# Two attention stages take their heads in pairs, and the second one's projection gets more raw buffers

### What does this kernel compute?

```python
def _neighbourhood_attention(q, k, v, k_ctx, v_ctx, rpb):
...
        s_lat = jnp.einsum('bqhd,bkhd->bhqk', q_row, k_blk).astype(jnp.float32) * scale + bias
        s_lat = jnp.where(col_ok, s_lat, -jnp.inf)
        s_ctx = jnp.einsum('bqhd,bchd->bhqc', q_row, k_ctx).astype(jnp.float32) * scale
        p = jax.nn.softmax(jnp.concatenate([s_lat, s_ctx], axis=-1), axis=-1).astype(v.dtype)
        return (jnp.einsum('bhqk,bkhd->bqhd', p[..., :nk], v_blk)
                + jnp.einsum('bhqc,bchd->bqhd', p[..., nk:], v_ctx))
...
def _mixer_gqa(xn, cn, w_in, w_out, q_g, k_g, cos, sin, need_ctx):
...
    k_all = jnp.concatenate([k, kc], axis=1)
    v_all = jnp.concatenate([v, vc], axis=1)
...
    o = lax.map(lambda qq: _attend(qq, k_all, v_all), qb)
    y = jnp.moveaxis(o, 0, 1).reshape(b, n, GQA_Q) @ w_out
```

### Which lines change?

In both attentions the heads go in pairs: unit 2n is of the even head, unit 2n+1 of the odd head, for the same queries, and their score matmuls alternate between partitions 0 to 63 and 64 to 127. In the first attention the bias has a buffer for each head of a pair, the masked bias is waited for mask by mask, and the transposes go two by two. The second attention is a new function. Its probabilities have four buffers instead of three and its transposed probabilities four instead of two (the xt region and r2), and the values product of a head, six key tiles, is spread in threes over later steps. The projection behind the second attention has six raw weight buffers that fill during the attention, instead of two.

```diff
+    for h in range(0, HEADS, 2):
+        groups += [(h + a, False, h * U + 2 * LT - 2 + a) for a in range(2)]
+        groups += [(h + a, True, h * U + 2 * U - 2 + a) for a in range(2)]
+
+    def unit(i):
+
+        return i // (2 * U) * 2 + i % 2, i % (2 * U) // 2
...
             def load_bias(h):
-                if h >= 1:
-                    sp.wait_ge(bias_ok, 3 * h)
+                if h >= 2:
+                    sp.wait_ge(bias_ok, 6 * (h // 2 - 1) + 5 + h % 2)
                 base = k.rpb_flat[0:1, 64 + h * 15 * 31 - QC:]
                 for a in range(ROWS):
                     src = bass.AP(base.tensor, base.offset + 31 * a, [[1, QC], [31, ROWS], [1, WIDE]])
-                    sp.dma_start(n["bias"][a * QC:(a + 1) * QC, :, :], src).then_inc(bias_in, 16)
+                    sp.dma_start(n["bias"][a * QC:(a + 1) * QC, h % 2, :, :], src).then_inc(bias_in[h % 2], 16)
             sp.dma_start(n["mask"], k.io["na_mask"]).then_inc(mask_in, 16)
             load_bias(0)
+            load_bias(1)
...
             def scores(i):
-                h, u = divmod(i, U)
+                pair_of = (i, i + 1)
                 if i >= 4:
-                    pe.wait_ge(exp_done, i - 3)
-                q = qT[rows_of(h), h // 2, u * P:(u + 1) * P]
+                    pe.wait_ge(exp_done, i - 2)
+                q = []
+                for j in pair_of:
+                    h, u = unit(j)
+                    q.append(qT[rows_of(h), h // 2, u * P:(u + 1) * P])
                 if is_lat(i):
-                    pe.matmul(score_ps(i)[:, 0:HALF], q, window(h, u), start=True, stop=True)
-                pe.matmul(score_ps(i)[:, HALF:] if is_lat(i) else score_ps(i), q, kT[rows_of(h), h // 2, N_LAT:TOK],
-                          start=True, stop=True).then_inc(s_done, 1)
+                    for j, qq in zip(pair_of, q):
+                        h, u = unit(j)
+                        pe.matmul(score_ps(j)[:, 0:HALF], qq, window(h, u), start=True, stop=True)
+                for j, qq in zip(pair_of, q):
+                    h, u = unit(j)
+                    pe.matmul(score_ps(j)[:, HALF:] if is_lat(j) else score_ps(j), qq, kT[rows_of(h), h // 2, N_LAT:TOK],
+                              start=True, stop=True).then_inc(s_done, 1)
...
             g = 0
-            for i in range(N + LAG + 2):
+            for i in range(0, N + LAG + 3, 2):
                 if i < N:
                     scores(i)
                 while g < len(groups) and groups[g][2] <= i - LAG - 1:
                     values(g)
                     g += 1
-                if LAG <= i < N + LAG:
-                    turn(i - LAG)
+                for j in (i - LAG, i - LAG + 1):
+                    if 0 <= j < N:
+                        turn(j)
...
-    prob = k.misc[:, 0:3 * TOK].rearrange("p (s n) -> p s n", s=3)
-    st = k.misc[:, 3 * TOK:3 * TOK + 18].rearrange("p (s a) -> p s a", s=3)
-    groups = [(h, h * U + U - 1) for h in range(HEADS)]
-
-    def scores_ps(n):
-        return k.ps[:, 2 * (n % 2):2 * (n % 2) + 2, :].rearrange("p a n -> p (a n)")[:, 0:TOK]
-
-    def prob_of(n):
-        return prob[:, n % 3, 0:TOK]
+    s_done, mx_done, exp_done, p_ok = k.sem("gqa_scores"), k.sem("gqa_max"), k.sem("gqa_exp"), k.sem("gqa_probs")
+    turned, pt_ok = k.sem("gqa_probs_T"), k.sem("gqa_probs_T_copied")
+    pv_done, o_ok, chain = k.sem("gqa_pv"), k.sem("gqa_o_taken"), k.sem("gqa_chain")
+    prob = k.misc[:, 0:4 * TOK].rearrange("p (s n) -> p s n", s=4)
+    st = k.misc[:, 4 * TOK:4 * TOK + 16].rearrange("p (s a) -> p s a", s=4)
+    pt = [[half.rearrange("p (s k t) -> p s k t", s=2, k=NT)[:, s] for s in range(2)] for half in (k.xt_r, k.r2)]
...
-            def scores(n):
-                h, u = divmod(n, U)
-                if n >= 2:
-                    pe.wait_ge(exp_done, n - 1)
-                pe.matmul(k.ps[:, 2 * (n % 2), :], qT(h, u), kT(h, 0, N_LAT), start=True, stop=True)
-                pe.matmul(k.ps[:, 2 * (n % 2) + 1, 0:N_CTX], qT(h, u), kT(h, N_LAT, TOK), start=True, stop=True)\
-                    .then_inc(s_done, 1)
-
-            def turn(n):
-                pe.wait_ge(p_ok, n + 1)
-                if n >= 1:
-                    pe.wait_ge(pt_ok, n)
+            def scores(i):
+                if i >= 2:
+                    pe.wait_ge(exp_done, i)
+                for a, b in ((0, N_LAT), (N_LAT, TOK)):
+                    for j in (i, i + 1):
+                        h, u = unit(j)
+                        mm = pe.matmul(score_ps(j)[:, a:b], g["qT"][rows_of(h), h // 2, u * P:(u + 1) * P],
+                                       g["kT"][rows_of(h), h // 4, a:b], start=True, stop=True)
+                        if a:
+                            mm.then_inc(s_done, 1)
...
+            def values(h, kt):
+                if kt == 0:
+                    pe.wait_ge(pt_ok, h // 2 * 2 * U + 2 * U - 1 + h % 2)
+                    if h >= 2:
+                        pe.wait_ge(o_ok, h - 1)
+                mm = pe.matmul(k.ps[:, 6 + h % 2, :], g["vd"][:, kt, h // 4, :], pt_of(h)[:, kt, :],
+                               start=(kt == 0), stop=(kt == NT - 1))
+                if kt == NT - 1:
+                    mm.then_inc(pv_done, 1)
+
+            products = [(h, kt) for h in range(HEADS) for kt in range(NT)]
+            for m in range(N // 2 + U + 1):
+                if m < N // 2:
+                    scores(2 * m)
+                for a in range(2):
+                    if 1 <= m <= N // 2:
+                        turn(2 * m - 2 + a)
+                    if m > U:
+                        first = 3 * (m - U - 1) + 2 * a
+                        for h, kt in products[first:first + 2 - a]:
+                            values(h, kt)
...
+            for i in range(N + 2):
+                if i < N:
+                    exponent(i)
+                if i >= 2:
+                    copy_turned(i - 2)
...
+            for m in range(N // 2 + U + 2):
+                if m < N // 2:
+                    for a in range(2):
+                        maximum(2 * m + a)
+                    for a in range(2):
+                        normalise(2 * m + a)
+                done = m - U - 1
+                if done >= 1 and done % 2 == 0:
+                    take(done // 2 - 1)
...
-    n["bias"] = k.rw[:, 20992:20992 + ROWS * WIDE].rearrange("p (r c) -> p r c", r=ROWS)
+    n["bias"] = k.overlay("na_bias", R3 + 7 * TOK, 2 * ROWS * WIDE).rearrange("p (s r c) -> p s r c", s=2, r=ROWS)
...
-                            rings(k, "gqaout", k.misc_at + 2560, 2, W, 4), k.xt_r)
-    attention_stage(k, "gqa", lambda h, u: g["qT"][half(h), h // 2, u * P:(u + 1) * P],
-                    lambda h, a, b: g["kT"][half(h), h // 4, a:b], lambda h, kt: g["vd"][:, kt, h // 4, :],
-                    oT, pt, out.early)
+                            rings(k, "gqaout", k.results_at + NT * D, 6, W, 4), k.xt_r)
```

More of the change, by code:

```diff
@@ L1090, in na_attention_stage @@
     pv_done, hi_ok, o_ok, chain = k.sem("na_pv"), k.sem("na_o_high"), k.sem("na_o_taken"), k.sem("na_chain")
-    bias_in, bias_ok, mask_in, set_ok = k.sem("na_bias_in"), k.sem("na_bias_masked"), k.sem("na_mask_in"), k.sem("na_constants")
+    bias_in = [k.sem(f"na_bias_in{a}") for a in range(2)]
+    bias_ok, mask_in, set_ok = k.sem("na_bias_masked"), k.sem("na_mask_in"), k.sem("na_constants")
     v_in = [k.sem(f"na_v_in{u}") for u in range(LT)]
     groups = []
-    for h in range(HEADS):
-        groups += [(h, False, h * U + LT - 1), (h, True, h * U + U - 1)]
+    for h in range(0, HEADS, 2):
[3 more added lines that the diff above has]
+        return i // (2 * U) * 2 + i % 2, i % (2 * U) // 2
     qT, kT, prob, st, pt, pt_ctx = n["qT"], n["kT"], n["prob"], n["stat"], n["pt"], n["pt_ctx"]
@@ L1099, in is_lat @@
     def is_lat(i):
-        return i % U < LT
+        return unit(i)[1] < LT
     def rows_of(h):
@@ L1148, in _ @@
             prefetch(sp)
-            for h in range(1, HEADS):
+            for h in range(2, HEADS):
                 load_bias(h)
@@ L1156, in _ @@
             pool.wait_ge(mask_in, 16)
[L1157 to L1160, removed]
+            last_block = (0, 2, 3)
+            for h in range(0, HEADS, 2):
                 for m, at in enumerate((BIAS_AT[0], BIAS_AT[1], BIAS_AT[3])):
-                    mask = n["mask"][:, m * KC:(m + 1) * KC].unsqueeze(1).to_broadcast([P, ROWS, KC])
-                    pool.tensor_tensor(n["masked"][:, h % 2, m, :, :], n["bias"][:, :, at:at + KC], mask, ALU.add)\
-                        .then_inc(bias_ok, 1)
+                    for a in range(2):
+                        if m == 0:
+                            pool.wait_ge(bias_in[a], 16 * ROWS * (h // 2 + 1))
+                        if h >= 2:
+                            pool.wait_ge(mx_done, (h - 2) * U + 2 * last_block[m] + a + 1)
+                        mask = n["mask"][:, m * KC:(m + 1) * KC].unsqueeze(1).to_broadcast([P, ROWS, KC])
```

(80 more changed lines are left out.)

4 lines of the change are left out of this document (2 added, 2 removed).

### What did one profiled run look like?

The page is one execution under the profiler, slowest core; times in us unless marked ns, Lnnn a source line. Parts: engine busy times, 40 slices in busy tenths (PEclk is TensorE's granted clock), DMA queues, the critical chain, the costliest instruction groups (busy, mean ns, idle before and its releaser), DMA issues. The chain is left out here.

```text
span 3404.5 us, 31874 instructions
## 1 busy us (share of the span) xinstructions
PE 2821.2 (83%) x12326; PEld 2112.6 (62%) x12334; DVE 1875.3 (55%) x2116; ACT 1546.4 (45%) x1729; POOL 674.1 (20%) x300
## 2 busy tenths in 40 slices
PE   6969898759997988549999998277998459999993
PEld 2359575547884556438888886264445448888882
DVE  6841735433214554418777775635554358777773
ACT  5530331221113443108777775313443147777772
POOL 0000002010001110024545553000000035554441
PEclk9978856879997799759999999596998679999996
DMA  8930000112214111309999995400001349999992
GB/s 304 335 105 2 6 0 1 50 56 68 87 31 73 10 12 56 154 23 362 379 367 371 372 374 191 167 26 13 0 1 44 146 170 378 365 367 370 362 361 98
DMA packets 170678, 566.52 MB, mean 166 GB/s; under 512 B 52739, under 2 KB 67691, under 8 KB 121323
## 3 DMA queue, kind: packets, MB, share of 16 engines
q1 hardware_dynamic: 151455, 543.43, 43.6%
q0 software_dynamic: 19072, 21.05, 1.8%
HBM read 567.01 MB, written 43.53 MB: 179 GB/s over the span
## 5 line engine op out<-in xcount | busy, mean ns | idle before, releaser
L1833 ACT ACTIVATE expert_parts<-expert_raw 128x2048 fp32r<-128x2048 f32 x384 | 732.8, 1921 | 235.0 <-PE ps L1672 149.4
L1732 DVE TENSOR_TENSOR expert_parts<-expert_raw,expert_parts 128x2048 fp32r<-128x2048 f32 x320 | 731.4, 2321 | 98.4 <-ACT expert_parts L1833 98.4
L1672 PE MATMUL ps<-expert_parts,expert_rows_T 128*128 128x512 f32 x3072 | 746.7, 398 | 4.7 <-DVE expert_rows_T L1890 4.7
L1672 PEld LDWEIGHTS ps<-expert_parts,expert_rows_T 128*128 128x128 f32 x3072 | 574.8, 189 | 140.5 <-DVE expert_rows_T L1890 5.5
L1672 PE MATMUL ps<-expert_parts,expert_hidden_T 128*128 128x512 f32 x1536 | 366.0, 394 | 7.5 <-issue 7.5
L1672 PEld LDWEIGHTS ps<-expert_parts,expert_hidden_T 128*128 128x128 f32 x1536 | 292.2, 190 | 71.0 <-issue 7.9
L1732 POOL TENSOR_TENSOR expert_parts<-expert_raw,expert_parts 128x2048 fp32r<-128x2048 f32 x64 | 302.2, 4722 | 22.2 <-ACT expert_parts L1833 20.5
L363 PE MATMUL ps<-const,work 128*128 128x128 f32 x224 | 52.9, 416 | 197.3 <-DVE work L345 101.2
L1694 POOL DMA_INDIRECT pairs<-expert_rows,misc x64 | 98.2, 1534 | 550.0 <-ACT expert_rows L1853 550.0
L1688 POOL DMA_INDIRECT expert_rows<-rows,misc x64 | 179.9, 2811 | 44.0 <-PE ps L1776 32.7
L363 PEld LDWEIGHTS ps<-const,work 128*128 128x128 f32 x224 | 42.6, 218 | 207.9 <-DVE work L345 106.1
(11 more groups left out here) (327 smaller groups left out, 4682.2 us busy)
## 6 DMA issues: line engine op xcount, KB each, us to landing
expert_raw<-in_moe_w_gate_dram SPq DMA_DIRECT2D x128, 1024.0 KB, 6.5
expert_raw<-in_moe_w_up_dram SPq DMA_DIRECT2D x128, 1024.0 KB, 7.3
expert_raw<-in_moe_w_down_dram SPq DMA_DIRECT2D x128, 1024.0 KB, 7.9
mod_raw<-in_w_mod_dram SPq DMA_DIRECT2D x48, 1024.0 KB, 6.2
naqkv_raw<-in_ab_w_in_dram SPq DMA_DIRECT2D x24, 512.0 KB, 3.6
work<-pairs SPq DMA_DIRECT2D x20, 512.0 KB, 9.5
work<-mods SPq DMA_DIRECT2D x16, 512.0 KB, 7.4
xbc_raw<-in_ab_w_in_dram SPq DMA_DIRECT2D x12, 512.0 KB, 5.2
```

What stands on the lines that cost most here:

```text
L1672: mm = pe.matmul(out, stat[a], move[b], start=(first and i == 0), stop=(last and i == 2))
L1732: return eng.tensor_tensor(r["low"][i % SPLIT], r["raw"][i % RAW], r["high"][i % SPLIT].bitcast(F32), ALU.subtract)
L1833: act.activation(r["high"][i % SPLIT], r["raw"][i % RAW], ACT.Copy).then_inc(hi_ok, 1)
```

### What were the times without the change?

| what | us |
|---|---|
| median of 3 runs (3400.57 to 3405.11) | 3402.49 |
| the profiled execution's own time | 3406.24 |
| its span in the trace | 3404.5 |
| TensorE busy over the span | 2821.2 (83%) |
| VectorE busy | 1875.3 (55%) |
| ScalarE busy | 1546.4 (45%) |
| 2500 to 2525 us (second attention): TensorE, VectorE, ScalarE busy | 23.58, 10.65, 10.37 |
| 1225 to 1250 us (first attention): TensorE, VectorE, ScalarE busy | 21.84, 17.01, 13.55 |
| 2600 to 2625 us (start of the second's projection): TensorE busy | 18.60 |

### What happened to the run time?

Faster: a run takes 3.2% less time than it did.

The kernel takes 3295.97 us after the change (median of 4 runs, 3293.92 to 3298.43). Its ratio to the kernel before is 0.9682, with a 95% interval of 0.9665 to 0.9699: 107.8 us less than the 3403.8 us of before in the same comparison.

A forecast was written before the change was run, and what follows sets the result against it. TensorE was taken to bound the kernel where the change acts. Savings of 39 + 30 (scores) + 17 (waits) - 8 (trailing values) + 3 (projection weights) = 81 us from 3402 gave 3321, stated as 3322 us, range 3282 to 3368.

The forecast's parts named there:

- Where TensorE bounds: Both attentions: TensorE bounds the kernel; VectorE and ScalarE are busy about half the time, so only TensorE's share is on the path.
- The scores side by side: Both attentions: heads on different partition halves save a third of the scores' time, 39 us in the second, 30 counted in the first.
- at best the second instruction of one head runs beside the first of the other: Scores of both attentions: each float32 matmul is two instructions, so only this overlap was expected, saving a third of their time.
- The order of work: Second attention: spread values fill waits for 17 us, less 8 back for the trailing values of the last two heads.
- the 17 us of filled waits: Second attention: values spread between two transposes fill the 17.9 us of waits for ScalarE's copy, say 17.
- the 8 us back: Second attention's end: values of the last two heads trail, about 13 us instead of 5, so 8 lost.
- The way that was named for the other side: Halves do not overlap; score banks freed in twos add 0.7 us over 80 pairs: 3449 us; chance of slower 0.05.
- The first attention, 30 us foretold: First attention's scores: a third saved would be 38 us; 30 counted, as short matmuls also pay for starting.
- The 3 us foretold: Projection behind the second attention: earlier weights are worth an estimated 3 us.

### Why the prediction held, and which of its steps did not

The prediction said 3322 us, 3282 to 3368; 3295.97 was measured, and the direction and the range hold. The sum was 81 us less and 107.8 were measured. That it came out in the range is partly luck: the halves were counted 11 us too high and the order of work 43 us too low, and of the mechanism several steps missed.

**Where TensorE bounds.** It was said that TensorE sets the pace of both attentions, and that only its share of the time is on the path. For the second attention before the change that is near the truth: TensorE was busy 22 to 24 of 25 us. With the change a pair of units takes 6.05 us where two units took 8.0, and what sets the 6.05 is a chain: scores of the even unit, their maximum on VectorE, the exponent on ScalarE, behind it ScalarE's copy of an older unit's transposed probabilities, the second transposes, the next scores. The second transposes start 0.15 us after that copy ends, and in a pair at full clock TensorE waits 0.33 us for it. In the first it is half true: TensorE set the pace, but at a granted clock of 0.82 and with waits between its bursts, and what moved was as much the clock and the waits as the scores.

**The scores side by side, 69 us foretold, 57.6 shown.** The prediction took a third of the scores' time off for the two heads on two halves of the partitions. With the odd head's scores made from the even head's half of the partitions, and everything else left, the second attention took 253.3 instead of 214.2 us, the first 267.1 instead of 248.6, and the kernel 3354.64 instead of 3295.97 us (50 us by the ratios to the kernel before). The step "at best the second instruction of one head runs beside the first of the other" was wrong: both instructions run beside both, eight take 1.49 us where they took 2.78 on one half. The third of the scores' time that was taken for it, 39 us in the second attention, met the 39.1 measured by coincidence. Of the 1.29 us of TensorE's time saved per pair 0.87 shorten the pair (28 us over 32 pairs): that is by how much earlier the even unit's scores are complete (1.59 instead of 2.45 us after their start), and the rest of the chain keeps its 4.46 us. The remaining 11 us go with a clock of 0.94 instead of 0.89 over the stage. In the first attention 30 were counted and 18.5 shown: TensorE was busy for 43.3 us less (190.1 instead of 233.4), and 24.8 of them became waits. The step that failed is the assumption that what is saved of TensorE's time comes off the stage.

**The order of work, 9 us foretold (17 for filled waits, 8 back for the tail) and 12 with the projection, 52.4 shown.** Against before, the kernel with both heads on one half, that is the change without the halves, is 18.8 us faster in the second attention and 33.6 in the first. In the second, TensorE's idle time fell from 23.6 to 8.0 us, so as a net the 17 us of filled waits were about right, and it was the 8 us back that were too many. But this net is a difference of two large terms which the prediction had only as a small one and as a rival. With one half for both heads and the values product whole behind the transposes the stage takes 323.9 us, 51.8 more than before, and issuing the same product in threes of key tiles saves 70.6 of it. The way that was named for the other side, an extra round of maximum and exponent for every pair, is thus real: the kernel with both edits took 3446.24 us, where the kernel before took 3409.6 beside it. What the round delays is ScalarE's copy, and the spread values give TensorE work while it waits for that copy. With the halves in place but the values whole TensorE waited 60.8 instead of 17.5 us in front of the transposes, and the kernel took 3366.26 us. A whole product between the scores and the transposes of a pair, as the kernel before has it, was not run; it might fill a part of the same wait.

**The first attention, 30 us foretold, 52.1 measured.** The step that failed is that only its scores were counted, and its waits and its clock were put at nothing. Its rows were of a stage at 0.82 of the full clock, and the prediction took its durations as fixed. Scores issued two units at a time, with the bias in two buffers, and both units of a pair from one head, take the stage to 216.2 us at a clock of 0.95: 84.5 less than before. TensorE's matmuls were busy for 204.4 us of it and for 252.4 of the 300.7 before, for the same work, so 48.0 us are shorter instructions and 36.5 are waits that went. The bias alone, put into the kernel before, is 6.6 of the 84.5. Pairing two heads instead costs 50.9 of it (267.1 us with both on one half), and the halves return 18.5: 84.5 - 50.9 + 18.5 = 52.1. So in this stage the outcome comes from the issue in twos, and the pairing of heads, which was put in for the halves, is a net loss of 32.4 us: with pairs within a head the kernel took 3259.42 us. The issue in twos changes both the scores and the transposes, which go two by two and one unit further behind the newest scores; no run takes these apart.

**Small terms.** The values of the last two heads were foretold to cost 8 us back. From the last transpose to the last matmul of the values, start to start, it was 10.8 us instead of 8.8, so 2 us. The projection with six raw buffers took 50.0 us from its first conversion to the start of its last matmul, and 50.2 before: it no longer waits for the load (10.0 us of DMA waits in the rows of its weights before, none after), but ScalarE then waits for TensorE to free the converted buffers, 21.6 instead of 11.6 us. The 3 us foretold are not there.

The main cause of the 107.8 us, then: in the second attention, 57.9 us, heads on two halves of the partitions (39.1) on top of an order that gives 18.8 with the values spread, and with the product whole behind the transposes would have lost 51.8; in the first, 52.1 us, the issue in twos (77.9 us, from 294.1 to 216.2 with the bias in two buffers in both kernels), less what the pairing of heads takes away.

### What carries over to other kernels?

Matmuls that contract 64 partitions are worth placing so that two of them stand near each other on different halves: a pair took 1.49 instead of 2.78 us, in alternating order or not. What it is worth is not TensorE's time saved but how much earlier the next engine gets its first input: 0.87 of 1.29 us per pair here. And the grouping that this needs changes what else comes in a row, and one should look at the granted clock and the waits of TensorE per stage first: pairing heads for the two halves gained in one attention, and lost 32 us in the other against pairs within a head with their scores one after the other. Where the score banks hold a single pair, it matters what TensorE has to do while ScalarE's copy is under way: pieces of the values product between the transposes instead of the whole behind them were worth 64.8 us with the halves and 70.6 without. And a row that names the engine waited for is to be checked against the program's own waits: here it named VectorE, and ScalarE's copy was what came last.

### What did the runs show of the hardware?

The two halves of the partitions take their matmuls independently: with four instructions of the even head ahead in the program, the odd head's first started 0.013 us after the even head's first.

TensorE's clock followed the order of the work with no change in its amount: with both heads' scores on one half of the partitions, the first attention ran at 0.83 of full with two heads paired and at 0.95 with pairs within a head, where the waits were at most 0.30 us in the stretch shown. After the change, at 0.85, the stretch shown has waits of 0.87 to 2.04 us. The Trainium skill (TensorE: Matmul & The Clock Gate, "What's actually happening") has the array at 1.2 GHz unless activity holds it at 2.4 GHz. The traces agree so far as the stage with more waits has the lower clock; which of the two comes first they do not show.

VectorE's division of one and the same size took twice as long while GpSimd added the mask. Timeline of the kernel after, all engines:

```profile
1151.75 0.49 DVE L1297 TENSOR_SCALAR misc<-misc 128x512 f32<-128x512 f32 x1
...
1153.43 0.73 POOL L1175 TENSOR_TENSOR work<-na_bias,work 128x256 f32<-128x256 f32 x1 [5.75 <-DVE misc L1289]
1153.46 0.98 DVE L1297 TENSOR_SCALAR negb<-negb,misc 128x512 f32<-128x512 f32 x1
```

It took 0.49 us at 1151.75 and 0.98 us at 1153.46, where the addition of 0.73 us on GpSimd had started 0.03 us earlier. Of the 64 divisions of this size in the stage, the 35 that met no addition took about 0.5 us, and 27 of the 29 that met one about 1.0 us. The Trainium skill (SBUF — State Buffer, "Who interferes with whom") has VectorE and GpSimd share one pair of ports under an exclusive lock. That the division is slower beside the addition agrees with the sharing; the 0.49 us more are less than the 0.70 us that were left of the addition, and no run here takes it apart.
